# Attention of a two-layer decoder step: query tiles taken in pairs, a short and a long one, group by group

## The diff under test

Tiles are taken as the pairs (3, 4), (0, 7), (1, 6) and (2, 5). For each pair and key head come the selected groups of both tiles, then the window groups of both. The selected probabilities of both tiles lie side by side in rows of 1,152 columns; the short tile's window rows, a second sum and the third high/low buffer lie in space borrowed from other tiles. Scores are spread over the blocks of both groups by their width. GpSimd keeps a sum for each tile of a pair, and makes the next pair's query parts, one key head at a time, behind the sums of both tiles. The first load of the bias brings 640 columns a head instead of 512, the second 384 instead of 512. Fewer parts of the output projection are prepared among the last blocks.

```diff
+LAG = 3
+BOTH = SEQ + P
+PAIRS = [(3, 4), (0, 7), (1, 6), (2, 5)]
+def is_long(i):
+    return i >= PT // 2
+def pair_of(i):
+    return next(p for p, x in enumerate(PAIRS) if i in x)
 def attention_units():
     units = []
-    for i in range(PT):
-        units.append(("c", i, 0))
+    for short, long in PAIRS:
         for g in range(KVH):
-            units += [(kind, i, g * HPG + c) for kind in "sw" for c in range(HPG)]
+            for kind in "sw":
+                units += [(kind, i, g * HPG + c) for i in (short, long) for c in range(HPG)]
+                if (kind, g) == ("w", 0):
+                    units.append(("c", short, 0))
+                if (kind, g) == ("s", 1):
+                    units.append(("c", long, 0))
     return units
@@ -110,12 +131,13 @@
 LATE_SAMPLES = [*range(PT - 1), PT, PT - 1]
-GROUPS = [(kind, i, g) for i in range(PT) for g in range(KVH) for kind in "sw"]
+GROUPS = [(kind, i, g) for pair in PAIRS for g in range(KVH) for kind in "sw" for i in pair]
...
+    units = attention_units()
+    steps = [("scores", n) for n in range(HPG)]
+    soon = []
+    unit = HPG
     waiting = []
     def one_block():
@@ -155,35 +174,41 @@
         steps.append(("values", (j, b)))
         if b == key_cols(kind, i)[0] // P - 1:
             steps.append(("copy_o", j))
-            soon.append([1 if i == 0 and g == 0 else 2, ("back", j)])
-            if kind == "w":
-                if g == KVH - 1:
-                    soon.append([4, ("out", i)])
-    for j, (kind, i, g) in enumerate(GROUPS):
-        nk = key_cols(kind, i)[0] // P
-        more = []
-        if j + 1 < len(GROUPS):
-            more = list(range(unit, last_unit(j + 1) + 1))
-            unit = max(unit, last_unit(j + 1) + 1)
-        if j % 4 == 3 and i + 1 < PT:
-            soon += [[nk + 4, ("c_turn", i + 1)], [nk + 6, ("c_values", i + 1)]]
-        if j % 4 == 1 and i + 1 < PT:
-            steps.append(("split_q", i + 1))
-        for b in range(nk):
+            soon.append([2, ("back", j)])
...
+    for both in range(len(GROUPS) // 2):
+        blocks = [(j, b) for j in (2 * both, 2 * both + 1) for b in range(key_cols(*GROUPS[j][:2])[0] // P)]
+        tiles = PAIRS[both // 4]
+        if both % 4 in (1, 2):
+            soon += [[2, ("c_turn", tiles[both % 4 - 1])], [4, ("c_values", tiles[both % 4 - 1])]]
+        end = unit
+        if 2 * both + 3 < len(GROUPS):
+            end = last_unit(2 * both + 3) + 1
+            if end < len(units) and units[end][0] == "c":
+                end += 1
+        total, given = sum(width(n) for n in range(unit, end)), 0
+        for t, (j, b) in enumerate(blocks):
+            while unit <= last_unit(j):
+                steps.append(("scores", unit))
+                given += width(unit)
+                unit += 1
             if len(waiting) == LAG:
                 values()
             steps.append(("turn", (j, b)))
             waiting.append((j, b))
-            take = -(-len(more) // max(1, nk - 1 - b))
-            for n in more[:take]:
-                steps.append(("scores", n))
-            more = more[take:]
-            if b == nk - 1 and j + 2 < len(GROUPS):
-                few = key_cols(*GROUPS[j + 1][:2])[0] // P <= FEW
-                end = last_unit(j + 2) if few else min(unit, last_unit(j + 2))
-                steps += [("scores", n) for n in range(unit, end + 1)]
-                unit = max(unit, end + 1)
+            while unit < end and given * (len(blocks) - 1) < total * (t + 1):
+                steps.append(("scores", unit))
+                given += width(unit)
+                unit += 1
+            if t == len(blocks) - 1 and unit < len(units):
+                steps.append(("scores", unit))
+                unit += 1
             one_block()
...
-FIRST_TILE = [((30, 7), ("woa_hi", 0)), ((31, 0), ("ya_hi", 0)), ((31, 1), ("woa_hi", 1)), ((31, 1), ("ya_lo", 0)),
-              ((31, 2), ("woa_hi", 2)), ((31, 2), ("ya_lo", 1)), ((31, 3), ("woa_hi", 3)), ((31, 3), ("woa_lo", 0)),
-              ((31, 4), ("woa_lo", 1))]
+FIRST_TILE = [((30, 1), ("ya_hi", 0)), ((31, 0), ("woa_hi", 0)), ((31, 0), ("ya_lo", 0)),
+              ((31, 1), ("woa_hi", 1)), ((31, 2), ("woa_hi", 2)), ((31, 3), ("woa_hi", 3)), ((31, 4), ("woa_lo", 0))]
...
-    out[at + 1:at + 1] = [("out_first", k) for k in range(4)] + [("woa_lo", k) for k in range(2, 5)]
+    out[at + 1:at + 1] = [("out_first", k) for k in range(4)] + [("ya_lo", 1)] + [("woa_lo", k) for k in range(1, 5)]
...
-        probs = {"s": view(region_w, 13056, HPG, SEQ), "w": view(region_w, 8448, HPG, WCOLS)}
+        probs_w = view(region_w, 8448, HPG, WCOLS)
...
-        p_hl2 = nc.alloc_sbuf_tensor_at("p_hl2", [P, 2, 512], F32R, offset=nc.sbuf_base - 4 * HALF * 2 * 2 * P)
-        p_hl = [p_hl01[:, 0], p_hl01[:, 1], p_hl2[:, :, :]]
+        wins_flat = sb("wins", [P, HALF * 2 * 2 * P])
+        wins = wins_flat[:, :].rearrange("p (s j n) -> p s j n", s=HALF, j=2)
+        acc_of = [samp_x[:, 0:512], acc]
+        p_hl2_lo = nc.alloc_sbuf_tensor_at("p_hl2_lo", [P, 512], F32R,
+                                           offset=nc.sbuf_base - 4 * (HALF * 2 * 2 * P - BOTH))
+        p_hl = [[p_hl01[:, j, 0], p_hl01[:, j, 1]] for j in range(2)] + [[p_hl2_hi[:, :], p_hl2_lo[:, :]]]
+        rows_s = [view(region_w, 13056 + c * BOTH, BOTH) for c in range(HPG - 1)] + [wins_flat[:, 0:BOTH]]
+        rows_w_short = [view(region_w, 13056 + 3 * BOTH, 512), region_m[:, 512:D], region_g[:, 0:512],
+                        region_g[:, 512:D]]
+        def prob_rows(kind, i, c):
+            if kind == "s":
+                at = 0 if is_long(i) else key_cols("s", PAIRS[pair_of(i)][1])[0]
+                return rows_s[c][:, at:at + key_cols("s", i)[0]]
+            return probs_w[:, c, :] if is_long(i) else rows_w_short[c]
...
-                c0 = SEQ // 2 * (1 - half)
+                c0, n = ((SEQ - WCOLS, WCOLS), (0, SEQ - WCOLS))[half]
...
+            def repeat_q(i, g):
+                m = q_order.index((i, g))
+                if pair_of(i):
+                    pool.wait_ge(scores_done, ends[group_at["w", PAIRS[pair_of(i) - 1][1], g]] + 1)
...
-                        pool.wait_ge(values_done, nth_turn[len(GROUPS) - 2, PT - 1] + 1)
+                        pool.wait_ge(values_done, nth_turn[len(GROUPS) - 3, PAIRS[-1][1]] + 1)
...
+            def add_selected(i, g):
+                pool.wait_ge(bank_empty, bank_use["back", group_at["s", i, g]] + 1)
+                if pair_of(i):
+                    pool.wait_ge(turned, bank_use["out", PAIRS[pair_of(i) - 1][is_long(i)]] + 1)
+                pool.tensor_tensor(sum_of(i, g), gated[0][:, :, 0], gated[0][:, :, 1], ALU.add).then_inc(acc_s, 1)
+            def add_others(i, g):
+                a = sum_of(i, g)
+                ac = acc_c_of[is_long(i)][:, g * 256:(g + 1) * 256].rearrange("p (c d) -> p c d", c=HPG)
+                n = of_kind["w", i, g]
+                pool.wait_ge(acc_s, of_kind["s", i, g] + 1)
                 pool.wait_ge(bank_empty, bank_use["c_values", i] + 1)
                 pool.tensor_tensor(a, a, ac, ALU.add).then_inc(acc_part, 1)
-                pool.wait_ge(acc_part, j + 1)
-                pool.wait_ge(bank_empty, bank_use["back", j + 1] + 1)
+                pool.wait_ge(acc_part, 2 * n + 1)
+                pool.wait_ge(bank_empty, bank_use["back", group_at["w", i, g]] + 1)
                 pool.tensor_tensor(a, gated[1][:, :, 0], a, ALU.add).then_inc(acc_part, 1)
-                pool.wait_ge(acc_part, j + 2)
+                pool.wait_ge(acc_part, 2 * n + 2)
                 pool.tensor_tensor(a, gated[1][:, :, 1], a, ALU.add).then_inc(acc_ready, 1)
...
-            for i in range(PT):
-                add_branches(i, 0)
-                if i + 2 < PT:
-                    pool.wait_ge(acc_ready, 2 * i + 1)
-                    repeat_q(i + 2)
-                    pool.wait_ge(q_lo, 2 * (i + 3))
-                add_branches(i, 1)
+            for p, (short, long) in enumerate(PAIRS):
+                for g in range(KVH):
+                    add_selected(short, g)
+                    add_selected(long, g)
+                    add_others(short, g)
+                    if (p + 1, g + 1) == (len(PAIRS), KVH):
+                        first_parts()
+                    add_others(long, g)
+                    if p + 1 < len(PAIRS):
+                        pool.wait_ge(acc_ready, of_kind["w", long, g] + 1)
+                        repeat_q(PAIRS[p + 1][0], g)
+                        repeat_q(PAIRS[p + 1][1], g)
+                        pool.wait_ge(q_lo, q_order.index((PAIRS[p + 1][1], g)) + 1)
...
-                    if kind == "c" and i == PT // 2:
+                    if (kind, i, h) == ("s", PAIRS[1][0], 0):
                         dve.wait_ge(bias_in[1], 16 * HEADS)
...
+                            before = c_order[c_order.index(i) - 1]
+                            dve.wait_ge(turned, bank_use["c_turn", before] + 1)
```

(148 more changed lines are left out.)

7 lines of the change are left out of this document (2 added, 5 removed).

## The program it belongs to

```python
def nsa_block(qb, qpos, kc, vc, kc_end, ks_t, vs_t, kw, vw, wpos, rel_bias):
    s_c = jnp.einsum('btghd,bngd->bghtn', qg, kc).astype(f32) * scale
    p_c = jax.nn.softmax(jnp.where(ok_c, s_c, NEG), axis=-1) * ok_c
    o_c = jnp.einsum('bghtn,bngd->btghd', p_c.astype(vc.dtype), vc)
    ...
    s_s = jnp.einsum('btghd,bgtkcd->bghtkc', qg, k_s).astype(f32) * scale + b_s
    p_s = jax.nn.softmax(s_s.reshape(B, NSA_KV_HEADS, HPG, Tb, n_key), axis=-1)
    o_s = jnp.einsum('bghtk,bgtkd->btghd', p_s.astype(v_s.dtype), ...)
    s_w = jnp.einsum('btghd,bkgd->bghtk', qg, kw).astype(f32) * scale
    ...
    p_w = jax.nn.softmax(jnp.where(ok_w, s_w, NEG), axis=-1)
    o_w = jnp.einsum('bghtk,bkgd->btghd', p_w.astype(vw.dtype), vw)
    return (o_c.reshape(shp), o_s.reshape(shp), o_w.reshape(shp))
# layer 0: o = g_c * o_c + g_s * o_s + g_w * o_w, times silu(z), then the output projection
```

## Where the time went without the edit

| what | value |
|---|---|
| time, median of 3 runs | 1090.98 us (1090.42 to 1093.77) |
| the profiled execution's own time | 1092.09 us |
| its span | 1090.3 us |
| TensorE busy | 1030.3 us, 94% |
| VectorE busy | 603.5 us, 55% |
| ScalarE busy | 451.1 us, 41% |
| GpSimd busy | 214.8 us, 20% |
| mean granted TensorE clock | 0.978 |
| all turns (`L1471`) on TensorE | 108.8 us, x696 |
| VectorE's subtraction of a block (`L2414`) | 90.5 us, x132, mean 689 ns |
| ScalarE's rounding of a block (`L1309`) | 77.3 us, x132, mean 586 ns |

### Its profile

One profiled execution on the slowest core, in us unless ns is written; L12 is line 12 of the kernel. 1 busy time (PEld: TensorE's weight loads), 2 busy tenths in 40 slices (PEclk: granted clock), 3 DMA queues, 4 the chain that ended last, 5 costly groups with the idle time before them and its releaser, 6 DMA issues.

```text
span 1090.3 us, 15280 instructions
## 1 busy us (share of the span) xinstructions
PE 1030.3 (94%) x5833; PEld 894.5 (82%) x5833; DVE 603.5 (55%) x1164; ACT 451.1 (41%) x762; POOL 214.8 (20%) x297
## 2 busy tenths in 40 slices
PE   6999999999999877899999998999999999999997
PEld 5889879998999865668787777887988999997884
DVE  5444221332334356898898886454698655574213
ACT  5331110120221354677687680232286655553101
POOL 2110469000000403533331123000021111000000
PEclk9999999999999968999999999999999999999998
DMA  8562014113210500000000221322401211031222
GB/s 267 158 207 82 20 51 113 42 40 114 80 39 22 172 0 1 2 1 2 1 1 1 78 78 60 115 97 82 121 20 39 58 40 39 20 155 64 101 78 82
DMA packets 64566, 74.79 MB, mean 69 GB/s; under 512 B 13665, under 2 KB 48529, under 8 KB 64494
## 3 DMA queue, kind: packets, MB, share of 16 engines
q1 hardware_dynamic: 61902, 70.75, 20.6%
q0 software_dynamic: 2496, 3.04, 0.9%
q10 hardware_dynamic: 96, 0.03, 0.0%
HBM read 62.17 MB, written 16.34 MB: 72 GB/s over the span
## 4 chain that ended last, share of the span: by engine, by line
PE 79%; DVE 9%; ACT 5%; issue 3%; DMA 1%; SPq 1%; POOL 1%; DVEq 0%; ACTq 0%; POOLq 0%
PE ps L1467 71%; PE ps L1471 8%; ACT region_w L1301 2%; ACT p_hl L1309 2%; DMA region_w<-in_w_in_a 1%; DVE region_w L2515 1%; DVE region_w L2389 1%; DVE p_hl L2414 1%; DVE region_w L2517 1%; DVE w_outc_lo L2573 1%; DVE region_w L2534 0%; DMA region_w<-in_x_prompt 0%; ACT parts L1317 0%; DVE region_w L2528 0%; DVE w_fm_hl L2131 0%
## 5 line engine op out<-in xcount | busy, mean ns | idle before, releaser
L1467 PE MATMUL ps<-hT_hi,w_fm_hl 128*128 128x352 f32 x768 | 153.7, 329 | 1.7 <-DVE region_w L2139 1.5
L1467 PE MATMUL ps<-h1T_hi,w_c_hl 128*128 128x352 f32 x768 | 149.9, 328 | 2.6 <-DVE h1T_lo L2445 1.5
L1467 PEld LDWEIGHTS ps<-h1T_hi,w_c_hl 128*128 128x128 f32 x768 | 128.9, 190 | 4.8 <-ACT region_w L1427 1.7
L1467 PEld LDWEIGHTS ps<-hT_hi,w_fm_hl 128*128 128x128 f32 x768 | 127.3, 190 | 4.1 <-issue 3.4
L1471 PE MATMUL ps<-ident,region_w 128*128 128x128 f32 (+1 forms) x696 | 108.8, 282 | 10.3 <-ACT region_w L1301 5.2
L1471 PEld LDWEIGHTS ps<-ident,region_w 128*128 128x128 f32 (+1 forms) x696 | 87.1, 146 | 35.7 <-DVE p_hl L2414 7.2
L2414 DVE TENSOR_TENSOR p_hl<-ps,p_hl 128x512 fp32r<-128x512 f32 x132 | 90.5, 689 | 38.2 <-ACT p_hl L1309 36.9
L1467 PE MATMUL ps<-p_hl,v_hl 128*128 128x512 f32 x264 | 92.8, 433 | 7.3 <-ACT parts L1317 3.8
L1309 ACT CAST p_hl<-ps 128x512 fp32r<-128x512 f32 x132 | 77.3, 586 | 51.7 <-PE ps L1471 50.8
L1301 ACT ACTIVATE region_w<-region_w,negm 128x640 f32<-128x640 f32 (+7 forms) x128 | 94.1, 737 | 10.3 <-DVE negm L2389 8.6
L2389 DVE CUSTOM_DVE_ANT_0 region_w<-ps,region_w 128x640 f32<-128x640 f32 (+7 forms) x128 | 88.4, 700 | 5.3 <-PE ps L1467 4.9
(11 more groups left out here) (341 smaller groups left out, 1831.3 us busy)
## 6 DMA issues: line engine op xcount, KB each, us to landing
region_w<-in_x_prompt SPq DMA_DIRECT2D x16, 512.0 KB, 3.9
region_w<-in_w_in_c SPq DMA_DIRECT2D x16, 512.0 KB, 3.8
region_w<-in_w_in_a SPq DMA_DIRECT2D x12, 512.0 KB, 3.8
rel_rows_dram<-rel_line_dram SPq DMA_DIRECT2D x8, 576.0 KB, 13.0
region_y<-in_w_in_a SPq DMA_DIRECT2D x8, 512.0 KB, 5.7
region_y<-in_cache_nsa SPq DMA_DIRECT2D x16, 256.0 KB, 3.0
region_w<-rel_rows_dram SPq DMA_DIRECT2D x16, 256.0 KB, 5.2
region_w<-in_w_out_a SPq DMA_DIRECT2D x2, 2048.0 KB, 7.8
```

The costliest lines, as they stand in the source:

```text
L1467: return nc.tensor.matmul(out, l, r, start=start, stop=stop, skip_group_check=True)
```

## Expected

The prediction took VectorE as the tighter engine in the attention stage, with TensorE's saving larger. 1090.98 us less 19.6 for the filled start plus 4 for the opening gave 1075.4; it predicted 1075.5 us, range 1066 to 1086.

## Measured

The edit hardly moved the run time (-0.41%).

| | time, us | ratio to the kernel before (95% interval) |
|---|---|---|
| kernel before | 1091.03 (1087.54 to 1093.77) | 1 |
| changed kernel | 1086.74 (1084.26 to 1089.33) | 0.9959 (0.9947 to 0.9971) |

The change makes the kernel faster by 4.3 us, 0.41%.

The account below looks back on a forecast made before the run.

Parts of the forecast that it names:

- the thin start would fill: Attention stage before 480 us: long tiles fill short tiles' gaps, so VectorE's 70.73 us of work takes 80.4 instead of 100 us.
- all stretches would run at the late rate: Attention stage: VectorE's late busy share, 140.81 / 160 = 0.88, was applied to its work before 480 us, saving 19.6 us.
- the opening takes back 4 us: Start of attention: first softmax covers 512 columns a head before the first turn and the stage opens cold, about 4 us lost.
- The way in which it could end slower: Short window groups: bunched scores make turns wait for exponentials, 1.5 us at each of 16 pair-groups, 24 us, giving 1099 us; slower 0.07.
- GpSimd's query parts behind the sums cost nothing: Late attention stage: GpSimd is busy only 40.00 of 160 us, so query parts behind the sums cost nothing.
- the end keeps its two stalls: End of attention: stalls of 2.36 and 2.88 us stay, output weights' parts come no later; counted as zero change.
- The sum: Whole kernel: 1090.98 - 19.6 + 4 = 1075.4 us, with the saving set by VectorE.

## Looking back

### Why the prediction was wrong

The main cause of the measured outcome: taking tiles in pairs is worth 16 to 18 us, and the order in which the change spreads their score units (a unit is the scores of one head of one tile) gives 11 to 13 us of it back. It puts up to three units of the short tile side by side between two turns, and scores have only two places. With the units spread by number instead of by width, nothing else changed, the kernel took 1073.26 us (0.9839 of before, against 0.9959 for the change); with the heads of the short and the long tile taken in turn it took 1074.44 us (0.9856). With the narrow units, those of the short tile, put side by side again, in the kernel that spreads by number, it took 1103.51 us.

Point by point:

- **That the thin start would fill: right up to 440 us, half of it by 480 us.** In the first 60 us of the stage VectorE's work rose from 36.41 to 50.22 us and TensorE's idle time fell from 14.7 to 5.6 us (60 less its busy 45.27 and 54.42). At the assumed share of 0.88 that is 15.7 us ahead by 440 us. By 480 us, where 19.6 us were expected, VectorE had worked 79.92 us against 70.73 us, and 10.4 us were left. The clock rose along with it, from 0.77 to 0.97, and the sum, which went by VectorE, had no term for that.
- **That all stretches would run at the late rate, VectorE busy for 0.88 of the time: wrong, and this is the step that failed.** After 440 us VectorE's share was 0.820, where it had been 0.876 before; over the whole stage it was 0.82 in both kernels. In the kernel before, the late stretch had tiles whose units are wide and stand mostly one to a gap, a gap being what lies between two turns. A pair mixes heads of 128 to 384 columns with heads of up to 1,024, and equal columns a gap means unequal units a gap: up to four at once and then none for some turns. TensorE can be two units ahead of VectorE. Its wait for VectorE's minimum between 440 and 640 us went from 0.9 to 12.2 us, to 5.7 and 5.3 us in the two orders that part the narrow units, and to 18.5 us in the one that puts more of them together.
- **That the opening takes back 4 us, by a wider first softmax and a cold start: too much.** From the first score product to the first turn the changed kernel takes 5.17 us (376.17 to 381.34) and the kernel before 4.24 us (377.21 to 381.45), so the wider softmax cost 0.9 us; and the clock over the first 60 us was 0.97.
- **The way in which it could end slower: the right place, the wrong wait and size.** It named the bunched scores of the next heads inside a short window group of five or six blocks, with turns waiting for exponentials, 24 us. The window groups of a pair have 6 to 9 blocks. Turns waited 1.7 us for exponentials in the whole stage, where it had been 5.2 us; the wait that grew was that of scores for the minimum before them, from 11.0 to 15.6 us. The bunching as a whole cost 11 to 13 us, and with the narrow units parted this wait was 9.2 us.
- **That GpSimd's query parts behind the sums cost nothing: right.** Without those of the second to fourth pair the kernel took 1087.14 us, against 1086.74 us. GpSimd's sums are not free: TensorE's waits for them in the stage rose from 2.5 to 7.2 us.
- **That the end keeps its two stalls and costs nothing more: right by the number, wrong by the path.** In the last 20 us before the first output product TensorE is busy for 14.17 us, before for 14.71. But the stalls of 2.36 and 2.88 us are gone, and one of 3.32 us, in which TensorE waits for GpSimd's sum of the last short tile, is there instead:

```profile
648.48 0.63 PE L1528 MATMUL ps<-ident,samp_x 128*128 128x128 f32 x4 [3.32 <-POOL samp_x L1152]
```

- **The sum.** 1075.5 us was forecast and 1086.74 us measured, outside 1066 to 1086. The kernel with the units spread by number, at 1073.26 us, lies near the sum, in part by luck: its VectorE share after 440 us is 0.863 and not 0.88, its opening cost less than 4 us, and VectorE's work within the stage is 4.6 us less (223.10 against 227.71 us), which the sum did not count.

The Trainium skill, "Perfetto Trace Analysis", section "Optimization Strategy", says that a kernel whose most-contended engine changes over time may gain from interleaving those regimes. Here TensorE is the busiest engine both at the start (45.27 of 60 us) and late (152.45 of 160 us), so the case is a wider one. In it, interleaving short and long tiles gave 16 to 18 us where the narrow units were parted, and 4.3 us where they were not.

What stays open: over the whole stage TensorE's idle time went from 33.3 to 36.1 us with the change and to 26.3 us with the units spread by number, and its busy time, for the same products, from 245.6 to 234.3 and 236.6 us. In these rows the busy time, and with it the clock, has the larger part in the gain; but no run changed the clock alone, and what the filled start would give without it is not shown. Of the 11 to 13 us, the shares of the two places for scores and of ScalarE's queue are not separated either.

### What to carry to other kernels

When work of unequal size is spread through a software pipeline, spread it by what holds it up: here a unit takes one of two places and one trip through another engine's queue whatever its width, so the count of units in a gap mattered before their columns. Before the rate of a full stretch is lent to a thin one, check that the new order also has that stretch's pattern, units per gap included. Add up TensorE's idle and busy time over the whole stage as well: a fuller start can be the same idle time in another place. After such a change, count the units between two turns in the list of steps: a row of threes and noughts is a wait that no sum of busy times shows.

### What the runs showed of the hardware

- The granted clock at the opening of the stage differs with the order. From 380 to 400 us it was 0.53 with the short tiles first and 0.91 with tiles 3 and 4 first, and TensorE ran 58 matmuls in those 20 us against 96. In the four other kernels that open with tiles 3 and 4 it was 0.83 or 0.84. In the kernel before and the changed one it had been 1.00 up to 380 us, and it fell after a stretch, 376 to 380 us, in which TensorE was busy for about 2 of 4 us (1.98 and 2.08). From 392 us on it was back at 1.00 in every kernel that opens with tiles 3 and 4; in the kernel before it stood at 0.50 from 384 to 400 us. The Trainium skill, "TensorE: Matmul & The Clock Gate", Part 1, says that the gate passes half the pulses, 1.2 GHz, when the array has been idle and all of them, 2.4 GHz, when it has been busy. The two levels, 0.50 and 1.00, are in these traces, and so is the fall behind TensorE's waits. The rise is less plain: in the kernel before the lower level still held from 392 to 400 us, where TensorE is shown busy for 7.68 of 8 us.
- The wait for a place grew with the number of bunches. From 380 us to the first output product TensorE waited for VectorE's minimum 9.2 and 7.7 us in the kernels with at most two units in a gap after the first pair, 15.6 us with six groups of three narrow units and six of two in one gap, and 22.9 us with twelve of three.

The first stretch of 20 us in the kernel before, and then in the changed one:

```profile
380.00:400.00 20.00, 15.31 (x58) 12.69 (x59) 10.27 (x52) 9.08 (x35) 1.20 (x1) 0.53 0.00 0
```

```profile
380.00:400.00 20.00, 16.96 (x96) 14.15 (x97) 14.56 (x34) 15.62 (x36) 0.16 (x1) 0.91 0.00 0
```
